# The last tile of a hybrid layer: an order and banks of its own, no state update, and blocks in scratch twice

**Profiler page.** How to read it: one execution, slowest core, us unless ns; L and a number is a source line. 1 busy time by engine, 2 the same in 40 slices (tenths; PEclk the granted TensorE clock), 3 DMA queues, 4 the chain that set the end, 5 groups by cost and what they waited for, 6 DMA issues and landing times.

```text
span 2068.6 us, 56649 instructions
## 1 busy us (share of the span) xinstructions
PE 1995.7 (96%) x22633; PEld 1565.0 (76%) x22633; DVE 1605.7 (78%) x5423; ACT 996.8 (48%) x3144; POOL 565.5 (27%) x841
## 2 busy tenths in 40 slices
PE   7589999999999999999999999999999999999995
PEld 6367777788778788778778877778877878877773
DVE  6898777788777778777778777777877777877773
ACT  6655444545454545444444545454544454444432
POOL 0222223232323233223223222323222323322221
PEclk9799999999999999999999999999999999999997
DMA  9001100111110111110011111011111011111001
GB/s 358 29 24 54 45 26 21 43 45 44 44 34 22 34 44 44 44 44 20 27 44 44 44 44 34 16 40 44 44 44 34 23 34 45 44 44 44 24 13 41
DMA packets 35513, 92.74 MB, mean 45 GB/s; under 512 B 9209, under 2 KB 13618, under 8 KB 35250
## 3 DMA queue, kind: packets, MB, share of 16 engines
q1 hardware_dynamic: 34818, 89.11, 13.3%
q10 hardware_dynamic: 432, 0.01, 0.0%
HBM read 71.28 MB, written 17.83 MB: 43 GB/s over the span
## 4 chain that ended last, share of the span: by engine, by line
PE 91%; DVE 4%; ACT 2%; issue 1%; DMA 1%; SPq 0%; POOL 0%; POOLq 0%; ACTq 0%; DVEq 0%
PE bank L502 32%; PE bank L509 19%; PE bank L694 16%; PE bank L517 10%; PE bank L662 2%; PE bank L638 1%; PE bank L651 1%; PE bank L437 1%; DVE w_raw L1434 1%; PE bank L557 1%; PE bank L534 1%; PE bank L539 1%; ACT w_raw L980 1%; PE bank L590 1%; DVE qkv L1054 1%
## 5 line engine op out<-in xcount | busy, mean ns | idle before, releaser
L502 PE MATMUL bank<-xt_half,w_raw 128*128 128x128 f16 x11904 | 731.3, 219 | 0.0
L502 PEld LDWEIGHTS bank<-xt_half,w_raw 128*128 128x128 f16 x11904 | 692.3, 98 | 28.2 <-issue 5.1
L509 PE MATMUL bank<-w_raw,xt_half 128*128 128x512 f16 (+1 forms) x2232 | 434.6, 347 | 11.6 <-ACT xt_half L754 9.6
L1054 DVE SCALAR_TENSOR_TENSOR qkv<-conv_in,cols,qkv 128x128 f32<-128x128 f32 x1152 | 391.5, 383 | 3.5
L509 PEld LDWEIGHTS bank<-w_raw,xt_half 128*128 128x128 f16 x2232 | 218.5, 99 | 173.0 <-issue 13.7
L694 PE MATMUL bank<-w_o,inv_t 128*128 128x512 f16 x768 | 171.0, 379 | 2.0 <-DVE inv_t L1386 2.0
L694 PE MATMUL bank<-w_o,out_b_half 128*128 128x512 f16 x762 | 169.7, 379 | 0.0
L1052 DVE TENSOR_SCALAR qkv<-conv_in,cols 128x128 f32<-128x128 f32 x384 | 90.9, 282 | 86.3 <-ACT halo L788 85.0
L694 PEld LDWEIGHTS bank<-w_o,inv_t 128*128 128x128 f16 x768 | 73.7, 98 | 85.5 <-DVE inv_t L1386 2.4
L694 PEld LDWEIGHTS bank<-w_o,out_b_half 128*128 128x128 f16 x762 | 73.3, 98 | 82.6
L754 ACT ACTIVATE xt_half<-bank,small 128x128 f16<-128x128 f16 x496 | 131.2, 415 | 3.8 <-DVE small L1478 3.6
(11 more groups left out here) (257 smaller groups left out, 3549.7 us busy)
## 6 DMA issues: line engine op xcount, KB each, us to landing
x_in<-in_x_dram SPq DMA_DIRECT2D x32, 512.0 KB, 3.5
x_in<-near_scratch SPq DMA_DIRECT2D x32, 512.0 KB
y_out<-in_x_dram SPq DMA_DIRECT2D x32, 512.0 KB, 3.5
out_dram<-y_out SPq DMA_DIRECT2D x32, 512.0 KB, 2.8
w_raw<-in_w_in_dram SPq DMA_DIRECT2D x8, 768.0 KB, 10.5
w_raw<-in_w_in_dram SPq DMA_DIRECT2D x16, 256.0 KB, 10.5
w_o<-in_w_out_dram SPq DMA_DIRECT2D x8, 512.0 KB, 12.3
w_raw<-in_w_in_dram SPq DMA_DIRECT2D x8, 384.0 KB, 10.6
```

Of the source, the lines that this page charges most:

```text
L502: last = mm(dst[:, 128 * b:128 * b + 128], w_half[:, c, ws, col:col + 128], xt_half[:, xs, c, :], start=(c == 0 and ws + xs == 0), stop=(c ...
L509: last = mm(dst[:, 0:n_col], xt_half[:, xs, c, :], w_half[:, c, ws, col:col + n_col], start=(c == 0 and ws + xs == 0), stop=(c == NC - 1 a ...
L1054: last = v.scalar_tensor_tensor(dst, conv_in[:, b, i:i + TOK], tap, dst, ALU.mult, ALU.add)
```

**Timings so far.**

| what | value |
|---|---|
| median of 3 runs | 2073.44 us (2072.71 to 2074.47) |
| profiled execution, its own time | 2070.44 us |
| its span | 2068.6 us |
| PE / DVE / ACT / POOL busy, share of the span | 96% / 78% / 48% / 27% |
| last step, from the end of the sum of tile 30 | 2004.8 to 2068.6 us |
| block load, 512 KB: issue to first use, last step | 2015.2 to 2021.9 us |

**Task.**

```python
proj = einsum('bsd,de->bse', rmsnorm(x, pre_norm_w), w_in)       # 3336 columns
qa, ka, va, za, ba, aa, qb, kb, vb, zb = split(proj)
# group A: silu(conv(q, k, v)), then chunk by chunk (64 tokens)
sol   = solve(I + lower(k_beta k^T * decay), [v_beta, k_beta * exp(G)])   # unit triangular
v_new = value - k_cum @ state
o     = q_exp @ state + attn_intra @ v_new
state = state * g_last + k_tail^T @ v_new
o_a   = rmsnorm(o) * silu(za)
# group B: rotary, window of two chunks, softmax with a sink per head
o_b   = softmax(q k^T, sink) @ v * silu(zb)
y     = concat(o_a, o_b) @ w_out
out   = x + rmsnorm(y, post_norm_w)
```

**Change tried.** In the last step only: the two Gram products go to banks 0 and 1 and do not wait for the previous tile's normalisation, which moves behind the block sums; the tail key product, the state update and the products for them are left out; the product of q with the state is made early into bank 0; the attention transposes and value products stand between the levels of the inversion; attention chunk 4 of the closing sum stands ahead of the DeltaNet products, chunks 5 to 7 behind them; DeltaNet chunks 0 to 3 are summed first for one half of the columns, then for the other; squares, post weight, scale, residual and store go by halves, the scale and residual on VectorE in one instruction instead of on two engines. In every step, the block rows are stored to scratch twice, and the broadcast load reads each copy for 8 partitions instead of one for 16.

```diff
+NEAR_COPIES = 2
-        near_dram = nc.dram_tensor("near_scratch", (128, 4 * BLOCK), F32, kind="Internal").ap()
+        near_dram = nc.dram_tensor("near_scratch", (NEAR_COPIES * 128 // BLOCK, 4 * BLOCK * BLOCK), F32, kind="Internal").ap()
...
-                    sp.dma_start(near_dram, m_near.rearrange("p h n -> p (h n)")).then_inc(near_stored, 16)
-                    sp.wait_ge(near_stored, (m + 1) * 16)
+                    copies = near_dram.rearrange("(b s) (j n) -> s b j n", s=NEAR_COPIES, j=BLOCK)
+                    for s in range(NEAR_COPIES):
+                        sp.dma_start(copies[s], m_near.rearrange("p h n -> p (h n)")).then_inc(near_stored, 16)
+                    sp.wait_ge(near_stored, (m + 1) * 16 * NEAR_COPIES)
+                    sp.dma_start(x_in[:, 0:BLOCK * 4 * BLOCK], near_dram.unsqueeze(1).broadcast_to(
+                        [NEAR_COPIES * 128 // BLOCK, BLOCK // NEAR_COPIES, 4 * BLOCK * BLOCK])).then_inc(block_loaded, 16)
...
+            for n in range(2):
+                done(sp, post_ready, NT - 1 + n)
+                sp.dma_start(out[0, bass.ds((NT - 1) * TOK, TOK), 512 * n:512 * n + 512],
+                             y_out[:, 512 * n:512 * n + 512]).then_inc(stored, 16)
...
+                def last_products():          # TensorE
+                    done(pe, m_ready, m)
+                    per_head(0, q4, state, qs_ready)
+                    done(pe, at_ready, m)
+                    level_p(4)
+                    done(pe, soft_ready, m)
+                    turn_soft()
+                    level_t(4)
+                    done(pe, soft_t_ready, m)
+                    done(pe, v_win_ready, m)
+                    done(pe, k_sq_ready, m)
+                    values(0)
+                    level_p(5)
+                    values(1, pv_ready)
+                    level_t(5)
+                    level_p(6)
+                    level_t(6)
+                    done(pe, out_b_ready, m)
+                    project_out(range(4, 5), out_b_half, True)
+                    done(pe, rhs_ready, m)
+                    done(pe, inverse_ready, m)
+                    per_head(6, inv_u, rhs, w_mm_ready)
+                    done(pe, w_ready, m)
+                    per_head(7, decay, cw, aw_ready)
+                    for i in range(1, 4):
+                        project_out(range(4 + i, 5 + i), out_b_half[:, :, i:, :], False, close=False)
+                    turn_o()
+                    done(pe, out_a_ready, m)
+                    for n in range(2):
+                        project_out(range(0, 4), out_a_half, False, y_ready, banks=(n,))
...
+                kk, kq = gram_banks(not proj)          # (0, 1) in the last step, (4, 5) else
+                if proj:
+                    done(pe, y_used, m - 1)
+                else:
+                    done(pe, gate_b_ready, m)
+                    done(pe, conv_in_ready[0], m)
...
+                def last_mix():               # VectorE
+                    inversion = invert_base(m)
+                    for _ in range(14):
+                        next(inversion)
+                    for _ in soft_sums():
+                        next(inversion)
+                    for _ in inversion:
+                        pass
+                    couple(4)
+                    done(dve, ks_ready, m)
+                    correct(range(2))
+                    update(4)
+                    couple(5)
+                    correct(range(2, 4)).then_inc(rhs_ready, 1)
+                    gate_out_b()
+                    update(5)
+                    round_out_b()
+                    couple(6)
+                    scale_qs(0)
+                    close_inverse()
+                    scale_w()
+                    add_o()
+                    o_argument()
+                    dve.wait_ge(pool_link, m * 3 + 1)
+                    done(dve, o_gated, m)
+                    v.tensor_tensor(mt[:, :, :], rhs[:, :, :], bc(o_f, 128), ALU.mult).then_inc(on_ready, 1)
+                    round_out_a()
+                    for n in range(2):
+                        done(dve, y_sq_ready, m + n)
+                        v.tensor_tensor(shared[:, 512 * n:512 * n + 512], bank[4 + n][:, :],
+                                        post_w[:, 512 * n:512 * n + 512], ALU.mult).then_inc(y_used, 1)
+                    done(dve, y_rs_ready, m)
+                    dve.wait_ge(res_loaded, NT * 16)
+                    for n in range(2):
+                        half = y_out[:, 512 * n:512 * n + 512]
+                        dve.wait_ge(y_used, m + n + 1)
+                        v.scalar_tensor_tensor(half, shared[:, 512 * n:512 * n + 512], y_rs, half, ALU.mult,
+                                               ALU.add).then_inc(post_ready, 1)
...
                     v.tensor_reduce(m_near, prod.rearrange("p h (b n) -> p h n b", n=BLOCK), AX_X, ALU.add).then_inc(
                         near_made, 1)
+                    if not proj:
+                        finish(m - 1)
...
+                    if not proj:              # ScalarE: ahead of the copies of the turned softmax
+                        copy_u(4)
                     done(act, soft_turned, m)
...
+                done(act, out_b_raw, m)
+                f(out_b_half[:, 0, :, :], heads(6), ACT.Copy).then_inc(out_b_high, 1)
+                if not proj:
+                    copy_u(6)
...
                     done(pool, o_gated, m)
-                    g.tensor_tensor(mt[:, :, :], rhs[:, :, :], bc(o_f, 128), ALU.mult).then_inc(on_ready, 1)
+                    if proj:
+                        g.tensor_tensor(mt[:, :, :], rhs[:, :, :], bc(o_f, 128), ALU.mult).then_inc(on_ready, 1)
...
-            post(NT - 1)
```

More of the change, by code:

```diff
@@ L341, in next_columns, with turned, gram_banks @@
             return v.rearrange("p s h (q w r) -> p (h q) s w r", w=2, r=m)[:, :, :, which, :]
-        def turned(lv):
-            return bank[6 if lv < 4 else 4][:, 0:128]
+        def turned(lv, last):
+            return bank[1 if last else 4][:, 0:128]
+        def gram_banks(last):
+            return (0, 1) if last else (4, 5)
         def t_even(lv):
@@ L538, in level_p @@
                             done(pe, to_ready, m)
-                        nc.tensor.transpose(turned(lv), t_odd(lv), ident).then_inc(t_turned[lv].sem, 1)
+                        nc.tensor.transpose(turned(lv, not proj), t_odd(lv), ident).then_inc(t_turned[lv].sem, 1)
                         return
@@ L569, in step, with turn_soft, values @@
                 q4, k4, v4 = qkv[:, 0:4, :], qkv[:, 4:8, :], qkv[:, 8:12, :]
+                def turn_soft():
+                    for hh in range(8):
+                        last = nc.tensor.transpose(heads(4 + hh // 4)[:, hh % 4, :], soft[:, hh, :], ident)
+                    last.then_inc(soft_turned, 1)
+                def values(kv, event=None):
+                    for a, v in enumerate((v_win, v_tok[1 - p])):
+                        for half in range(2):
+                            hh = 4 * half + 2 * kv
+                            last = mm(heads(6)[64 * half:64 * half + 64, 2 * kv:2 * kv + 2, 64 * a:64 * a + 64],
+                                      v[:, 64 * kv:64 * kv + 64], soft[:, hh:hh + 2, 64 * a:64 * a + 64],
+                                      start=True, stop=True)
+                    if event is not None:
+                        last.then_inc(event, 1)
@@ new lines, in turn_o, with project_out @@
+                def turn_o():
+                    done(pe, on_ready, m)
+                    done(pe, qs_used, m)
+                    for h in range(4):
+                        last = nc.tensor.transpose(heads(3)[:, h, :], mt[:, h, :], ident)
+                    last.then_inc(o_turned, 1)
+                def project_out(chunks, src, begin, event=None, close=True, banks=range(2)):
+                    for i, c in enumerate(chunks):
+                        for xs, ws in ((0, 0), (0, 1), (1, 0)):
+                            for n in banks:
+                                last = mm(bank[4 + n][:, :], src[:, xs, i, :],
+                                          w_out_half(c, m)[:, ws, 512 * n:512 * n + 512],
+                                          start=(begin and i == 0 and xs + ws == 0),
+                                          stop=(close and not begin and i == len(chunks) - 1 and xs == 1))
+                    if event is not None:
+                        last.then_inc(event, 1)
@@ L603, in step @@
                 fill(3)
-                done(pe, y_used, m - 1)
-                per_head(4, k4, k4, gram_t)
+                kk, kq = gram_banks(not proj)
[4 more added lines that the diff above has]
+                    done(pe, conv_in_ready[0], m)
+                per_head(kk, k4, k4, gram_t)
                 done(pe, qkv_ready[0], m)
-                per_head(5, k4, q4, gram_t)
+                per_head(kq, k4, q4, gram_t)
                 done(pe, out_a_ready, m - 1)
@@ L628, in step @@
```

(114 more changed lines are left out.)

18 lines of the change are left out of this document (3 added, 15 removed).

**Forecast.** TensorE was taken to bound the kernel up to the last step, where a chain of waits counts. Gains of 1.2 + 1.4 + 0.8 + 0.8 + 2.4 + 0.2 = 6.8 us, taken as 6.2, gave 2067.2 us, between 2064.3 and 2070.4.

**Outcome.** Change in run time: -0.5%.

| | before | after |
|---|---|---|
| median, measured side by side (6 runs each) | 2074.34 us (2072.71 to 2075.96) | 2064.22 us (2063.31 to 2066.29) |
| ratio, with its 95% interval | | 0.995 (0.994 to 0.9961) |
| profiled execution, its span | 2070.44, 2068.6 us | 2063.36, 2061.6 us |

The medians differ by 10.1 us, the two profiled executions by 7.1. Both differences have to be accounted for. First the profiled pair. The kernel's last step begins at the end of the closing sum of tile 30, at 2004.8 us before and 2004.4 after.

The account below looks back on a forecast made before the run.

Parts of the forecast that it names:

- The doubled scratch should change nothing in 31 of 32 mixings: All steps but the last: block load hidden behind the projection, so storing block rows twice was forecast to gain nothing there.
- The front: Start of the last step: previous tile's scaling moved behind the block sums lets key norms start 1.2 us earlier.
- Store and load of the blocks: Last step's chain: load falls from 6.77 to 5.1 us, second store gives back about 0.3; saves 1.4.
- The levels and products: Last step's inversion levels and DeltaNet products: two products leave the path, chunk 4 goes ahead at half clock; 0.5 us gained.
- 0.3 for scaling the output on VectorE: Last step, output scaling done on VectorE: 0.3 us gained.
- The end: After the closing sum: half the squares and one addition leave, 0.8; GpSimd residual addition goes, 2.4; store in halves, 0.2 us.
- The closing sum at half clock: Last step: smaller product groups keep TensorE at half clock, sum 5.37 becomes about 10.7 us, total about 2074; within 0.2%: 0.20.

**Why the prediction failed.**

The main cause of the measured gain is the last tile's own end and order, some 6 of 10 us; the doubled scratch gives the rest, 3 to 4 us, most of it in the steps before the last. With the end alone the kernel took 2070.09 us beside 2074.16, 4.1 us less: the last scale and residual addition go through VectorE by halves, and from the end of the closing sum to the end of the span 5.6 us pass instead of 9.3. With the new order of the last tile as well, but one copy in scratch, it took 2068.09, 2.0 us less again. With both copies it takes 2064.22 (beside a kernel before at 2074.34), 3.9 us less, of which the traces show 1.1 in the last step; both copies put into the kernel before, and nothing else, gave 2.8 us.

The prediction was 2067.2 us, between 2064.3 and 2070.4, by a sum of 6.8 us in the last step shaded to 6.2. The direction was right. The time fell just below the range, by 0.1 us, and the gain was 10.1 us instead of 6.2 (the kernel before took 0.9 us more in the runs beside the change than in those the forecast started from). Two steps made the difference.

- **"The doubled scratch should change nothing in 31 of 32 mixings"**, since the block load is hidden behind the projection. This step failed. The load was hidden, but with a median of 0.28 to 0.46 us to spare in the four profiles with one store and one copy; the first profile showed next to no wait in the middle steps because that execution had no late load. When a late load happens, the step pays more than its lateness: a store that landed after 3.75 us instead of 1.44 made VectorE 2.26 us late, TensorE idle for 2.19 us and then run at half clock, and that step 4.1 us longer. With a second store but the load still from one copy the kernel took 7.3 us more than before: VectorE waited 0.83 to 1.54 us in six middle steps, and these were 1.0 to 1.7 us longer. With both copies read the load takes 4.5 instead of 6.7 us, 1.50 us are spare, and stores that held the load off for 3.9 and 4.0 us passed without a wait; no middle step of the three profiles with both copies read is lengthened.
- **One execution was read as the kernel.** The profiled run of 2070.44 us was below all six timed runs beside the changed kernel (2072.71 to 2075.96). Profiled again, the same kernel's last step was 1.4 us longer up to the end of the closing sum: 0.9 among the DeltaNet products, where TensorE's clock rose later (6.44 us instead of 5.54), and 0.6 at the front, where the Gram products ran at half clock for longer. Four of the five profiles with the old order of the last tile have it at 55.7 to 56.0 us up to the end of the sum, the first alone at 54.5; the changed kernel has it at 51.5. The 6.8 us forecast for the last step match the 6.65 of the pair of traces, but this is partly luck of the profile that was taken: against the other four the last step gains about 8 us.
- **The front, 1.2 us:** 1.25 in the pair of traces, and 1.5 to 2.1 against the other four profiles of the old order.
- **Store and load of the blocks, 1.4 us in the last step:** the load was sized well (4.9 us against 5.1 forecast), the second store was not: it costs 1.1 us, not 0.3, and 0.8 us remain. That the load is faster because fewer partitions read one row is not shown: it also lands in sixteen parts instead of eight.
- **The levels and products, 0.5 us, and 0.3 for scaling the output on VectorE:** 0.48 and 0.40 in the traces. But the reason given was half wrong: attention chunk 4 ahead of the DeltaNet products was booked as a cost. With it put back behind them the kernel took 2067.09 us, 2.9 above the changed kernel, and the last step was 2.3 us longer in the trace. The chunk's six products take 2.67 us at half clock, but behind them the DeltaNet products take 1.41 and 1.17 us instead of 2.04 and 2.08, and the chunk is out of the way when the output is ready to be turned; with the chunk put back, this turn came 2.4 us later, behind 24 products of which the first ran at half clock. The Trainium skill, "TensorE: Matmul & The Clock Gate", section "Wait — 56ns, not 53.3ns?", gives 426.7 ns and 215.7 ns from start to start of products of 512 columns at the two clocks; the trace of the changed kernel agrees within 5%, with 445 ns (2.67 us for six) and 224 ns (5.37 us for 24).
- **The end, 0.8 + 2.4 + 0.2 us:** 3.7 in the traces, 4.1 in the time with the end alone.
- **The closing sum at half clock**, the way to no gain: it did not happen, the sum takes 5.37 us before and after.

What stays open: how much of the 3.9 us each execution owes to late loads. That the doubled scratch gains in the middle steps by removing late loads is inferred from single late loads and what they cost; the only profile that lost several microseconds in this way with one store is that of the slowest of eight runs. A profile shows one execution, and of four with one store and one copy read, two had a lengthened middle step, by 0.7 in one and by 0.5 and 4.1 us in the other. The timed runs fit: they spread over 5.3 to 7.8 us in the three kernels with one store and one copy (8 to 29 runs each), over 2.4 to 3.9 us in the three with both copies read (6 to 10 runs). Up to 2 us of each spread arise before the first closing sum ends, whatever the number of copies. What makes a store land late now and then was not tried.

**What to carry to other kernels.**

A transfer that no wait names can still cost: ask how long before its first use it lands, in the worst step and not only on average, and compare that with how late such a transfer can be. In a tail where TensorE waits often, try independent products in the waits ahead of the dependent ones: here that was worth 2.3 us in the trace, since they were out of the way of a later dependent step and the clock was back before it. Take several executions before a difference of some microseconds is worked out from one.

**What the runs showed of the hardware.**

- 512 KB broadcast from eight rows of 4 KB, each read for 16 partitions, lands in 6.7 us (median of 32 loads); from sixteen rows, each read for 8, in 4.5; a plain load of 512 KB in 3.5. The first lands in eight parts by the updates of its semaphore, the other two in sixteen.
- One 32 KB store lands in 1.44 us, and took 3.75 once in four profiles (2.3 at most otherwise); two hold the next load off for 2.5 us (interleaved copies) or 1.9 (separate regions) in the median, and for 3.3 to 4.2 us in one to five of 30 middle steps. Each of the interleaved stores lands in eight parts, each of the others in sixteen.
- A wait of 2.2 us on TensorE within a busy stretch was followed by products of 512 columns at 460 ns each.
- The same work until the end of the first closing sum took 165.8 to 166.2 us in four profiles and 167.5 to 167.9 in the other four.
